# A residual stream laid out by blocks of 512 tokens, and the first unit's input in four transfers of 1 MB

### Which function is being tuned?

```python
def modulate_norm(h, g, shift, scale):
    return rms_norm(h, g) * (1.0 + scale) + shift

def gated_residual(h, y, g, gate):
    return h + gate * rms_norm(y, g)

def reference(...):
    for i in range(DEPTH):
        mod_ctx = (silu_ctx @ mod_w[i] + mod_b[i])[None, None, :]
        mod_lat = (silu_c @ mod_w[i] + mod_b[i])[:, None, :]
        ...
        u_lat = modulate_norm(h_lat, norm_mix_pre[i], s1l, sc1l)
        if i % N_MIXERS == 0:
            y_lat = short_conv_mixer(u_lat, conv_w_in[j], conv_k[j], conv_w_out[j])
        else:
            ...
        h_lat = gated_residual(h_lat, y_lat, norm_mix_post[i], g1l)
        f_lat = conv_ffn(modulate_norm(h_lat, norm_ffn_pre[i], s2l, sc2l), ffn_w_up[i], ffn_conv[i], ffn_w_down[i])
        h_lat = gated_residual(h_lat, f_lat, norm_ffn_post[i], g2l)
```

### Which lines change?

`h`, `x_in` and `h_out` go from (chunk, token) to (block of 512 tokens, chunk, token in the block). Four chunks of one block thus lie side by side, 8 KB per partition in memory and in SBUF alike, and the first unit's input is issued as four transfers of 1 MB; the transfers of the other units and of the output keep their size of 256 KB. All operations on `h` still read 512 elements in a row. The diff also adds two generators and two switches (`KVCT`, `ST1`) that are off; they are left out here, as are the other places where only the index of `h` changes in the same way.

```diff
+XP = 4
...
-    x_in = din("x_in", [128, KC, TT])
+    x_in = din("x_in", [128, 6, KC, 512])
...
-    h_out = dout("h_out", [128, KC, TT])
+    h_out = dout("h_out", [128, 6, KC, 512])
...
-        h = h_t[:].rearrange("p (k t) -> p k t", k=KC)
+        h = h_t[:].rearrange("p (b k t) -> p b k t", b=6, k=KC)
...
         def load_x(ui, after=(), cts=(0, 1), q="sp"):
             for ct in cts:
-                for kc in range(KC):
-                    c0 = ui * 1024 + ct * 512
-                    P.dma(q, h[:, kc, c0:c0 + 512], x_in[:, kc, c0:c0 + 512], 262144,
-                          reads=list(after), writes=[("h", kc, 2 * ui + ct)])
+                hb = 2 * ui + ct
+                for kc in range(0, KC, XP):
+                    P.dma(q, h[:, hb, kc:kc + XP, :], x_in[:, hb, kc:kc + XP, :], 262144 * XP,
+                          reads=list(after), writes=[("h", k, hb) for k in range(kc, kc + XP)])
...
-                        P.op("act", lambda e, s=s, kc=kc, hc=hc: e.activation(out=sqv(s), in_=h[:, kc, hc:hc + 512], func=AF.Square),
+                        P.op("act", lambda e, s=s, kc=kc, hc=hc: e.activation(out=sqv(s), in_=h[:, hc // 512, kc, :], func=AF.Square),
                              reads=[("h", kc, ht)], writes=[s], cost=c_act(512))
...
-            P.op("dve", lambda e: e.scalar_tensor_tensor(out=h[:, :, 1023], in0=hx_t[:, 0:8], scalar=hx_t[:, 8:9], in1=h[:, :, 1023],
+            P.op("dve", lambda e: e.scalar_tensor_tensor(out=h[:, 1, :, 511], in0=hx_t[:, 0:8], scalar=hx_t[:, 8:9], in1=h[:, 1, :, 511],
                                                          op0=ALU.mult, op1=ALU.add), reads=["hx", "hr"] + hk, writes=hk, cost=0.17)
...
-                    P.dma("sp", h[:, kc, c0:c0 + 512], x_in[:, kc, c0:c0 + 512], 262144,
+                    P.dma("sp", h[:, 2 * ui + ct, kc, :], x_in[:, 2 * ui + ct, kc, :], 262144,
                           reads=[("ra", 2 * i)], writes=[("h", kc, 2 * ui + ct)])
```

More of the change, by code:

```diff
@@ L45 @@
 XD = ()
+XP = 4
+KVCT = False
+ST1 = False
 XL = 5
-PVG = ((0,1,2,3,4,5),(6,7))
+PVG = ((0, 1, 2, 3, 4, 5), (6, 7))
 SBY = "pe"
@@ L616, in norm_gen @@
                     if sq == "act":
-                        P.op("act", lambda e, s=s, kc=kc, hc=hc: e.activation(out=sqv(s), in_=h[:, kc, hc:hc + 512], func=AF.Square),
+                        P.op("act", lambda e, s=s, kc=kc, hc=hc: e.activation(out=sqv(s), in_=h[:, hc // 512, kc, :], func=AF.Square),
                              reads=[("h", kc, ht)], writes=[s], cost=c_act(512))
                     else:
-                        P.op(sq, lambda e, s=s, kc=kc, hc=hc: e.tensor_tensor(out=sqv(s), in0=h[:, kc, hc:hc + 512], in1=h[:, kc, hc:hc + 512], op=ALU.mult),
+                        P.op(sq, lambda e, s=s, kc=kc, hc=hc: e.tensor_tensor(out=sqv(s), in0=h[:, hc // 512, kc, :], in1=h[:, hc // 512, kc, :], op=ALU.mult),
                              reads=[("h", kc, ht)], writes=[s], cost=c_dve(512) if sq == "dve" else c_pool(512))
@@ L632, in norm_gen @@
                     P.op("dve", lambda e, kc=kc, t=t, hc=hc, rs=rs, tv=tv: e.tensor_tensor(
-                        out=tv(t), in0=h[:, kc, hc:hc + 512], in1=fbv(rs), op=ALU.mult),
+                        out=tv(t), in0=h[:, hc // 512, kc, :], in1=fbv(rs), op=ALU.mult),
                         reads=[("h", kc, ht), rs], writes=[t], cost=c_dve(512))
@@ L644, in norm_gen, with norm_stats, norm_apply @@
                             reads=rk, writes=[UK(ct, alt)[kc]], cost=c_dve2(512))
+                    if kc % 2:
+                        yield
+        def norm_stats(U, out):
+            for ct in range(2):
+                ht = 2 * U.ui + ct
+                ss = Tile(PB, 1)
+                rs = Tile(EV, 1)
+                for kc in range(KC):
+                    s = Tile(SQ, 1)
+                    P.op("act", lambda e, s=s, kc=kc, ht=ht: e.activation(out=sqv(s), in_=h[:, ht, kc, :], func=AF.Square),
+                         reads=[("h", kc, ht)], writes=[s], cost=c_act(512))
+                    ones_sum(s, kc, ss, None, "pe")
+                    if kc % 2:
+                        yield
+                rstd(ss, rs, evv, 512, D)
+                out.append(rs)
+                yield
+        def norm_apply(U, l, ai, bpart, rss, split=False):
+            mv, cf = mvs[l], cfs[l]
+            for ct in range(2):
+                ht = 2 * U.ui + ct
+                rs = rss[ct]
+                for kc in range(KC):
+                    t = Tile(TM, 1)
+                    P.op("dve", lambda e, kc=kc, t=t, ht=ht, rs=rs: e.tensor_tensor(out=fbv(t), in0=h[:, ht, kc, :], in1=evv(rs), op=ALU.mult),
+                         reads=[("h", kc, ht), rs], writes=[t], cost=c_dve(512))
+                    A, B = cf[:, ai, kc, U.v:U.v + 1], mv[:, bpart * 8 + kc, U.v:U.v + 1]
+                    dst = u[:, kc, ct * 512:(ct + 1) * 512]
+                    rk = [t, ("coef", l, ai, U.v)] + modk(l, bpart, U.v)
+                    if split and kc % 2:
+                        P.op("act", lambda e, t=t, A=A, B=B, dst=dst: e.activation(out=dst, in_=fbv(t), func=AF.Identity, scale=A, bias=B),
+                             reads=rk, writes=[UK(ct)[kc]], cost=c_act(512, 1))
+                    else:
+                        P.op("dve", lambda e, t=t, A=A, B=B, dst=dst: e.tensor_scalar(
+                            out=dst, in0=fbv(t), scalar1=A, scalar2=B, op0=ALU.mult, op1=ALU.add),
+                            reads=rk, writes=[UK(ct)[kc]], cost=c_dve2(512))
                     if kc % 2:
@@ L663, in rstd_and_add @@
                     o.prio += LATE
-                    hv = h[:, m, hc0:hc0 + 512]
+                    hv = h[:, hc0 // 512, m, :]
                     if n == 512:
@@ L675, in rstd_and_add @@
                     if last and n == 512:
-                        P.dma("sp", h_out[:, m, hc0:hc0 + 512], hv, 262144, reads=[hk], is_output=True)
+                        P.dma("sp", h_out[:, hc0 // 512, m, :], hv, 262144, reads=[hk], is_output=True)
             for ci, ct in enumerate(U.cts):
@@ L760, in fix_column @@
                 for m in range(KC):
-                    P.dma("sp", h_out[:, m, 512:1024], h[:, m, 512:1024], 262144, reads=[hk[m]], is_output=True)
+                    P.dma("sp", h_out[:, 1, m, :], h[:, 1, m, :], 262144, reads=[hk[m]], is_output=True)
         def mm_pair(T, wt, inner, lo, alt=False):
@@ L977, in qk_gen, with v_gen @@
             P.op("dve", lambda e: e.tensor_tensor(out=dst, in0=evv(Y), in1=evv(X), op=ALU.add), reads=[Y, X], writes=dk, cost=c_dve(512))
-        def v_gen(U):
-            wt = load_w(wv, KC * 256)
-            for tt in range(8):
+        def v_gen(U, half=None, wt=None):
+            wt = wt or load_w(wv, KC * 256)
+            for tt in (range(8) if half is None else range(4 * half, 4 * half + 4)):
                 vch = (4 + U.h0 // 128 + tt) if U.sample else tt
@@ L1003, in attn_in_gen @@
                     P.dma("sp", tab[:, a, :], rope[a, :, U.h0:U.h0 + 1024], 524288, writes=G(TB0 + a * 2048, TB0 + (a + 1) * 2048))
-            if kv:
+            if kv and KVCT:
+                wt = load_w(wv, KC * 256)
+                wk = [load_w(wqk[hd], KC * 128) for hd in (8, 9)]
+                for ct in range(2):
+                    yield from v_gen(U, ct, wt)
+                    for x in range(2):
+                        qk_gen(U, wk[x], 8 + x, ct)
+                        yield
+            elif kv:
                 yield from v_gen(U)
-            for hd in ([8, 9] if kv else []) + (list(range(8)) if q else []):
+            for hd in ([8, 9] if kv and not KVCT else []) + (list(range(8)) if q else []):
                 wt = load_w(wqk[hd], KC * 128)
@@ L1182, in build_program @@
         make_identity()
+        rss = []
+        if ST1:
+            run(norm_stats(S1, rss))
         run(attn_in_gen(S0, True, False))
         attn_setup()
-        run(norm_gen(S1, 1, 0, 0, split=True))
+        run(norm_apply(S1, 1, 0, 0, rss, split=True) if ST1 else norm_gen(S1, 1, 0, 0, split=True))
         run(attn_in_gen(S1, True, True))
@@ L1284, in _host_layout @@
         xa = np.concatenate([xs, xp], axis=0)
-        m["x_in"] = f(xa.reshape(TT, KC, 128).transpose(2, 1, 0))
+        m["x_in"] = f(xa.reshape(6, 512, KC, 128).transpose(3, 0, 2, 1))
         m["ckT"] = f(inp["cache_k"][b, 0].transpose(2, 1, 0))
@@ L1305 @@
         r = res.results[b]
-        ho = np.asarray(r["h_out"]).transpose(2, 1, 0).reshape(TT, D)
+        ho = np.asarray(r["h_out"]).transpose(1, 3, 2, 0).reshape(TT, D)
         y_sample[b] = ho[:TS]
```

### Where does the old version spend its time?

How to read it: one execution, slowest core, us unless ns; L and a number is a source line. 1 busy time by engine, 2 the same in 40 slices (tenths; PEclk the granted TensorE clock), 3 DMA queues, 4 the chain that set the end, 5 groups by cost and what they waited for, 6 DMA issues and landing times.

```text
span 2586.5 us, 38407 instructions; the slowest of 8 cores (2577.8 to 2586.5 us)
## 1 busy us (share of the span) xinstructions
PE 2428.2 (94%) x14042; PEld 1183.5 (46%) x14042; DVE 1502.2 (58%) x1866; ACT 1367.8 (53%) x1975; POOL 507.2 (20%) x468
## 2 busy tenths in 40 slices
PE   1999999999999999998999999998899999999997
PEld 0444444444444444444476447643344444443443
DVE  0657575876677577755611561163887577747743
ACT  2444435553344434445799779978744355424432
POOL 1010001440144024302500130010143024203410
PEclk9999999999999999998999999999999999999999
DMA  8657454883575366535730220041343444356433
GB/s 175 143 92 149 67 98 73 124 126 113 121 116 110 115 118 115 107 113 105 93 48 2 46 34 1 2 95 21 58 74 72 153 87 75 99 139 138 74 107 132
DMA packets 72121, 241.09 MB, mean 93 GB/s; under 512 B 9088, under 2 KB 10624, under 8 KB 71424
## 3 DMA queue, kind: packets, MB, share of 16 engines
q0 software_dynamic: 43136, 147.34, 35.5%
q1 hardware_dynamic: 28800, 91.28, 11.0%
HBM read 371.24 MB, written 26.21 MB: 154 GB/s over the span
## 4 chain that ended last, share of the span: by engine, by line
PE 71%; ACT 9%; DVE 7%; issue 7%; DMA 6%; POOL 0%; SPq 0%; DVEq 0%; ACTq 0%; POOLq 0%
PE ps L769 36%; PE ps L699 22%; ACT ev L1027 7%; DVE ev L861 3%; PE ps L942 3%; DMA h<-x_in 2%; PE ps L1069 2%; PE ps L1061 2%; PE ps L594 2%; DMA wsl<-wds 1%; PE ps L972 1%; DMA ra<-modw 1%; DVE ra L660 1%; DVE h L666 1%; DMA ra<-rope 1%
## 5 line engine op out<-in xcount | busy, mean ns | idle before, releaser
L769 PE MATMUL ps<-u,wsl 128*128 128x512 bf16 x4608 | 1023.1, 380 | 28.7 <-DVE ev L861 24.6
L861 DVE SCALAR_TENSOR_TENSOR ev<-ps,par,ev 128x1023 f32<-128x1023 f32 (+1 forms) x528 | 663.7, 1278 | 208.2 <-ACT zb L855 119.3
L769 PEld LDWEIGHTS ps<-u,wsl 128*128 128x128 bf16 x4608 | 445.6, 98 | 579.7 <-issue 61.8
L699 PE MATMUL ps<-ra,wsl 128*128 128x512 bf16 x2880 | 649.5, 380 | 10.0 <-DMA wsl<-wds 9.9
L851 ACT ACTIVATE ev<-ps,par 128x1024 f32<-128x1024 f32 x264 | 293.7, 1113 | 298.2 <-PE ps L769 294.2
L699 PEld LDWEIGHTS ps<-ra,wsl 128*128 128x128 bf16 x2880 | 279.7, 98 | 351.4 <-issue 23.9
L866 POOL TENSOR_TENSOR ra<-ev 128x1024 bf16<-128x1024 f32 x120 | 286.2, 2385 | 384.1 <-DVE ev L861 322.2
L1027 ACT ACTIVATE ev<-ps 128x1024 bf16<-128x1024 f32 x336 | 319.7, 1022 | 10.7 <-PE ps L1061 4.8
L864 ACT ACTIVATE ev<-ev 128x1024 f32<-128x1024 f32 x132 | 139.2, 1056 | 186.7 <-DVE ev L861 186.2
L1069 PEld LDWEIGHTS ps<-ra,ev 128*128 128x128 bf16 x2560 | 168.4, 98 | 67.6 <-issue 2.1
L1069 PE MATMUL ps<-ra,ev 128*128 128x129 bf16 x2560 | 195.5, 220 | 0.9 <-ACT ev L1027 0.7
(11 more groups left out here) (114 smaller groups left out, 1808.8 us busy)
## 6 DMA issues: line engine op xcount, KB each, us to landing
wsl<-wup POOLq DMA_DIRECT2D x132, 512.0 KB, 5.9
wsl<-wds SPq DMA_DIRECT2D x84, 704.0 KB, 4.5
wsl<-win POOLq DMA_DIRECT2D x24, 768.0 KB, 9.0
wsl<-modw POOLq DMA_DIRECT2D x29, 512.0 KB, 6.5
h<-x_in SPq DMA_DIRECT2D x48, 256.0 KB, 10.2
h_out<-h SPq DMA_DIRECT2D x48, 256.0 KB, 5.5
wds<-wdn POOLq DMA_DIRECT2D x16, 704.0 KB, 13.0
ra<-modw POOLq DMA_DIRECT2D x19, 512.0 KB, 13.0
```

Source lines behind the costliest of these rows:

```text
L699: ins = e.matmul(psv(b), w3[:, k, :], rhs_fn(k, ct), start=(k == 0), stop=(k == nk - 1))
L769: ins = e.matmul(psv(T, ct * 512, 512), w3[:, kc, lo:lo + 128], ud[:, kc, ct * 512:(ct + 1) * 512], start=(kc == 0), stop=(kc == KC - 1))
L861: return e.scalar_tensor_tensor(out=dst, in0=src, scalar=fck(j, s, c), in1=dst, op0=ALU.mult, op1=ALU.add)
```

### What were the times without the change?

| | before |
|---|---|
| time, median of 3 | 2587.76 us (2587.6 to 2588.33) |
| profiled execution | 2587.52 us, span of the slowest core 2586.5 us |
| spans of the 8 cores | 2577.8 to 2586.5 us |
| granted TensorE clock | 0.988 to 0.991 |
| TensorE matmul busy | 2428.2 us (94%) |
| VectorE, ScalarE, GpSimd busy | 58%, 53%, 20% |

### What was expected?

Input sharing full DMA engines was taken to bound the first 69 us, TensorE the rest. Matmuls starting near 50 gain up to 19 us, less 3 us for later loads and new issue order: 2572 us, range 2563 to 2583.

### What happened to the run time?

Faster: a run takes 0.67% less time than it did.

| | before | after |
|---|---|---|
| time, median | 2587.96 us | 2570.39 us |
| ratio | | 0.9933, 95% interval 0.9916 to 0.995 |
| profiled execution | 2587.52 us | 2569.98 us |
| span of its slowest core | 2586.5 us | 2568.9 us |
| first convolution matmul, 8 cores | 67.4 to 69.4 us | 48.9 to 50.5 us |

The kernel became 17.6 us faster.

The account below looks back on a forecast made before the run.

Parts of the forecast that it names:

- the sum for 8 KB packets: Input load before the first convolution matmul: packets of about 0.45 us, all 4 MB in about 31 us instead of 57.
- The 57 us from which the prediction started: Start of the kernel before: one wait for the residual stream runs from 11.60 to 56.81 us.
- The counter-case: First 69 us: 2 KB packets or late modulation blocks, nothing starts sooner, new order loses microseconds: 2592 us; same 0.12, slower 0.06.

### Why was the prediction right?

**The main cause.** Input packets of 8 KB in place of 2 KB give the input a larger share of the DMA engines while weights stream beside it. The input was the last thing that the first convolution matmul waited for; it now lands by 28.8 us instead of after 57, and the first matmul starts at 50.17 instead of 68.77 us. Two runs show that neither the layout nor the number of transfers does this: with the new layout and sixteen transfers of 2 KB packets the kernel took 2591.49 us, with the old layout and four transfers of 1 MB, still in 2 KB packets, 2588.38 us, against 2588.55 before. Sixteen transfers with 8 KB packets gave the whole gain, 2571.47 us.

**The turns.** The prediction took the engines to serve one packet of each queue in turn. The packet counts of the traces show it directly. DMA queues while both had work (packets, MB, share of the engines): of the kernel before, 12 to 42 us; of the kernel after, 10 to 28 us; and of a kernel that left the input alone and halved the packets of seven of the eight modulation blocks, 12 to 40 us.

```profile
q0 software_dynamic: 1030, 3.97, 76.1%
q1 hardware_dynamic: 1031, 1.88, 25.8%
```

```profile
q1 hardware_dynamic: 410, 2.95, 51.2%
q0 software_dynamic: 413, 1.50, 49.6%
```

```profile
q0 software_dynamic: 1529, 2.79, 64.7%
q1 hardware_dynamic: 1530, 2.78, 38.7%
```

Both queues moved the same number of packets, whatever their length. The input's bytes thus rose with the length of its own packets (1.88 MB in 30 us, then 2.95 MB in 18 us) and fell with the length of the other queue's. With four transfers of 1 MB in 2 KB packets the queues were as even, 1024 to 1021 packets from 12 to 42 us, and with sixteen transfers of 8 KB packets 465 to 464 from 10 to 28 us. In these two runs a transfer has 32 rows and 2 rows for each engine, against the 8 of a weight block, so the engines did not take turns by whole transfers. The Trainium skill's page "DMA: Bandwidth & Descriptors", section "Queues, rings and completion order", states that each engine goes round the queues it has work for and switches at packet bounds. This case's traces agree, with the counts just given; but the page has 9 to 17 descriptors (single orders to move bytes) as typical for such a packet, and here a turn of one row fits.

**The sizes.** In the sum for 8 KB packets two errors nearly cancelled. One packet in nine is a small one (228 of 2062 in the kernel before were under 512 B), so a transfer takes each engine nine turns and not eight. And an 8 KB packet was not four times as long as a 2 KB one: by the shares above, small packets counted in, a packet of the input took 0.12 us before and 0.36 us after, where 0.45 was predicted. Nine turns of these means come to 4.3, 6.3 and 2.7 us. Measured were 4.3 us for 256 KB before (3.9 predicted), (28.8 - 9.9) / 3 = 6.3 us for 1 MB after (6.6 predicted), and 2.7 us on average for 256 KB with halved weight packets. The 57 us from which the prediction started was the twelfth of the sixteen transfers; the last four came after it.

**The modulation weights slip a little.** They were to be pushed from 41.4 to about 43 us, and the first convolution weights to about 48. The last block landed at 5.39 + 39.4 = 44.8 us, 3.4 us later than before, and the first convolution weights at 5.91 + 43.9 = 49.8 us, 0.4 us ahead of the first matmul. The fourth block slipped most: its matmuls begin at 31.99 instead of 23.57 us, and the chain of waits now begins with it. By these times the gain is bounded: input that arrived still sooner would find TensorE waiting for weights. No run tried it.

**What reaches the end.** The start moved by 18.6 us (predicted: up to 19) and the end by 17.6 in the span; 3 us were taken off for later loads and for an issue order computed anew, without a sum behind them. The second reason was empty: all four compute engines keep the order that they had. The first was there, at 2.7 us on the slowest cores: the first unit's convolution stage grew from 90.6 to 93.3 us. That this comes so near to 3 is luck. The second unit's input is now asked for at 68.25 us, while weights are still streaming, and no longer at 87.1. ScalarE and TensorE pay for it, in two waits that the same stage before does not have. From the waits of the kernel after, 50.1 to 143.4 us (waiting operation, what released it, us in total, times, longest), first of ScalarE, then of TensorE:

```profile
ACT sq L620 <- DMA h<-x_in: 6.3, 3, 5.6
```

```profile
PE ps L810 <- ACT bb L861: 2.8, 1, 2.8
```

The square for the second unit stands in ScalarE's order ahead of a convolution step that TensorE needs. That is read from the trace; no run with that input moved was made. The other cores bear it out: on the one core on which TensorE had no such wait, core 4, the stage took 90.3 us after and 91.1 before. Of the slowest cores, the stages behind keep the remaining 15.6 to 15.9 us to the end of attention, and the last stage shows 2.0 us more. But they are two different cores, and on one and the same core the stages behind differ by more than that between the two traces (core 7: 1116.2 and 1107.1 us for the second stage), so how the sum of 17.6 us comes about behind the first stage stays open.

**The counter-case.** Packets cut at 2 KB, or weights pushed back to 57 us, would have left 2592 us. Neither happened: in the first 57 us 864 packets carried 4.50 MB, where 2106 had carried 3.83.

### What carries over to other kernels?

When a load that everything waits for shares the DMA engines with bulk loads, compare the packet lengths of the two queues, not only the bytes: a layout in which four rows become one run of 8 KB quartered the number of its long packets and brought the critical input in twice as fast, at no more engine time. Merging transfers without lengthening the run brought nothing here. Then look at which load ends the stage next, and at what an earlier start triggers: on the slowest cores 2.7 of 18.6 us went to the next unit's input, which was suddenly asked for in the middle of the weights.

### What did the runs show of the hardware?

Two queues that both had work moved equal numbers of packets in all five windows above (410 and 413 packets in the smallest, 1529 and 1530 in the largest), while a packet of the one took up to three times as long as one of the other (0.355 us for weights, 0.12 us for input, in the kernel before). One of 8 KB took less than four times one of 2 KB (0.36 against 0.12 us, the small ones counted in).

SyncE's issuing of input was stretched while the engines were full, and this cost nothing: sixteen 256 KB transfers with 2 KB packets took 25.48 us to issue, sixteen with 8 KB packets 9.38 us, four of 1 MB with 2 KB packets 7.39 us, and the last of these kernels was no faster than the first. With the weight packets halved, the first sixteen, unchanged, took 16.73 us to issue. The speed of the issuing queue was a symptom of how fast the engines took its packets, as far as these four kernels show.
